# Attention outputs transposed eight units behind their head, the last four blocks between the first GLU steps

### Which function is being tuned?

```python
proj = layer_norm(x) @ w_in                # q, k, v, c_val, c_gate
for h in range(4):                          # differential attention, causal, ALiBi
    a = softmax(q0 k0 + bias) - lam * softmax(q1 k1 + bias)
    att[h] = rms_norm(a @ v[h], subln_g) * 0.8
glu = c_val * sigmoid(c_gate)
c = silu(group_norm(causal_depthwise_conv(glu, width 31))) @ w_pw + b_pw
x = layer_norm(ALPHA * x + concat(att, c) @ w_o)
x = layer_norm(ALPHA * x + cross_attention(x, mem) @ w_o_mem)
x = layer_norm(ALPHA * x + (silu(x @ w_gate) * (x @ w_up)) @ w_down)
```

### What was edited?

Four things change. The transposes of a head's outputs enter the plan 8 units behind the head's last unit instead of 4. Those of the last head, which stood at the end of phase A ahead of `gluh`, are issued after `gluh` and the first GLU step, in bank 0 instead of bank 7, and the wait for their copy ahead of phase B is gone. On VectorE `copy_out(u)` is issued before the piece copies `fill(u)` of the same unit. The memsets of the two spread buffers clear 4 columns of each of 4 rows instead of all 640.

```diff
@@ make_plan
-                if (J, hh) in LAST_OF and LAST_OF[J, hh] + 4 == u:
+                if (J, hh) in LAST_OF and LAST_OF[J, hh] + 8 == u:
                     pending.append(("ft", J, hh, 0, 1))
-            if J and LAST_OF[J - 1, 3] + 4 == u:
+            if J and LAST_OF[J - 1, 3] + 8 == u:
                 pending.append(("ft", J - 1, 3, 0, 1))
...
-    plan[NU] = pending + [("ft", NQT - 1, 3, 0, 1)]
+    assert not pending
+    plan[NU] = [("ft", NQT - 1, 3, 0, 1)]
...
-            _bk = 4 + _n0 % 4 if _u < 0 else 7
+            _bk = 4 + _n0 % 4 if _u < 0 else 0 if _u == NU else 7
@@ pool_phase_b
             for b in range(2):
-                h.memset(Xc[b], 0.0).then_inc(*T.pool_init.mark("xc"))
+                h.memset(Xc[b][:, :, 636:640], 0.0).then_inc(*T.pool_init.mark("xc"))
@@ pe_phase_b
             w.wait_ge(*T.act_p.at(LASTU))
             w.wait_ge(*T.dve_oc.at(4 * NQT - 1, 2))
-            w.wait_ge(*T.dve_ev.at("ft", NQT - 1, 3))
             for s in SCHED:
                 k = s[0]
+                if s == ("glu", 0, 1):
+
+                    for kd, a, b, p, n in PLAN[NU]:
+                        piece(kd, a, b, p, n)
                 take(s)
@@ pe_program
-            for kd, a, b, p, n in PLAN[NU]:
-                piece(kd, a, b, p, n)
-
-            pe_phase_b(h, w, mm)
+
+            pe_phase_b(h, w, mm, piece)
@@ dve_phase_a
                 if u < NU:
+                    copy_out(u)
                     fill(u)
-                    copy_out(u)
```

More of the change, by code:

```diff
@@ L767, in pool_phase_b, with pe_phase_b @@
                                         op0=ALU.mult, op1=ALU.add).then_inc(*T.pool_ln.mark("nmr", ck, li, tb))
-        def pe_phase_b(h, w, mm):
+        def pe_phase_b(h, w, mm, piece):
             def take(s):
```

### What does the profiler show before the change?

The page is one execution under the profiler, slowest core; times in us unless marked ns, Lnnn a source line. Parts: engine busy times, 40 slices in busy tenths (PEclk is TensorE's granted clock), DMA queues, the critical chain, the costliest instruction groups (busy, mean ns, idle before and its releaser), DMA issues.

```text
span 3272.7 us, 60591 instructions; the slowest of 8 cores (3256.9 to 3272.7 us)
## 1 busy us (share of the span) xinstructions
PE 2979.1 (91%) x22400; PEld 1510.7 (46%) x22400; DVE 1430.3 (44%) x2576; ACT 1536.2 (47%) x1701; POOL 373.4 (11%) x741
## 2 busy tenths in 40 slices
PE   6889898999999999999758999999999999999996
PEld 2344444445455555554424444444444444444442
DVE  4544433232322212122155547465574655647452
ACT  1456567778798898898522221222112221221220
POOL 1111111111100000000112001020110202101000
PEclk9999999999999999999979999999999999999998
DMA  6213545466320001121436566665666556666443
GB/s 153 72 49 57 94 75 96 64 94 93 66 61 11 19 16 40 56 75 41 159 99 190 160 204 188 216 196 184 202 218 202 182 193 208 206 208 203 154 171 110
DMA packets 207715, 416.11 MB, mean 127 GB/s; under 512 B 56386, under 2 KB 119490, under 8 KB 206404
## 3 DMA queue, kind: packets, MB, share of 16 engines
q1 hardware_dynamic: 150628, 352.50, 33.7%
q0 software_dynamic: 56800, 59.73, 11.5%
HBM read 403.78 MB, written 72.36 MB: 145 GB/s over the span
## 4 chain that ended last, share of the span: by engine, by line
PE 79%; DVE 8%; DMA 5%; issue 4%; POOL 1%; ACT 1%; DVEq 0%; SPq 0%; POOLq 0%; ACTq 0%
PE PS L1334 76%; DMA U<-gls 2%; DMA U<-wsf 2%; DMA U<-xkv 1%; PE PS L1344 1%; DVE U L1018 1%; PE PS L846 1%; DVE U L1599 1%; DMA xhs<-U 1%; POOL U L1282 1%; DVE U L1481 1%; DVE U L1037 1%; DVE U L1614 1%; DVE U L1605 0%; DVE U L1594 0%
## 5 line engine op out<-in xcount | busy, mean ns | idle before, releaser
L1334 PE MATMUL PS<-U 128*128 128x129 bf16 (+6 forms) x20976 | 2877.4, 311 | 121.9 <-DMA U<-gls 25.6
L1334 PEld LDWEIGHTS PS<-U 128*128 128x128 bf16 (+2 forms) x20976 | 1411.2, 98 | 1553.8 <-issue 702.4
L1698 ACT ACTIVATE U<-PS,U 128x1024 bf16<-128x1024 f32 (+3 forms) x1152 | 1150.1, 1044 | 281.3 <-PE PS L1334 264.2
L996 ACT ACTIVATE U<-PS 128x512 f32<-128x512 f32 x176 | 105.0, 597 | 447.8 <-PE PS L1334 447.8
L1131 DVE TENSOR_TENSOR U<-U,PS 128x512 bf16<-128x512 f32 x176 | 120.8, 687 | 239.6 <-PE PS L1334 235.8
L1011 DVE SCALAR_TENSOR_TENSOR U<-U,PS 128x512 f32<-128x512 f32 x192 | 125.5, 685 | 179.2 <-PE PS L1334 179.2
L1040 DVE SCALAR_TENSOR_TENSOR U<-U 128x1024 f32<-128x1024 f32 x128 | 164.4, 1284 | 13.9 <-DVE U L1037 0.5
L1037 DVE SCALAR_TENSOR_TENSOR U<-U 128x1024 f32<-128x1024 f32 x128 | 163.8, 1279 | 4.9 <-POOL U L759 4.9
L961 ACT ACTIVATE U<-U 128x1024 bf16<-128x1024 f32 x32 | 39.5, 1238 | 241.0 <-POOL U L766 241.0
L756 POOL TENSOR_SCALAR U<-U 128x1 f32<-128x1 f32 x96 | 21.4, 223 | 1041.6 <-DVE U L1023 1040.2
L1018 DVE BATCH_NORM_STATS2 U<-U 128x6 f32<-128x512 f32 x192 | 123.1, 683 | 5.2 <-DVE U L1011 1.2
(11 more groups left out here) (93 smaller groups left out, 1197.8 us busy)
## 6 DMA issues: line engine op xcount, KB each, us to landing
U<-wsf SPq DMA_DIRECT2D x256, 512.0 KB, 4.7
U<-wsm SPq DMA_DIRECT2D x128, 512.0 KB, 5.3
U<-xkv SPq DMA_DIRECT2D x92, 512.0 KB, 5.3
U<-rowp SPq DMA_DIRECT2D x56, 512.0 KB, 6.3
y<-U SPq DMA_DIRECT2D x32, 512.0 KB, 3.8
xs<-U SPq DMA_DIRECT2D x8, 1024.0 KB, 3.9
U<-xs SPq DMA_DIRECT2D x8, 1024.0 KB, 6.9
wsf<-w_gate POOLq DMA_DIRECT2D x11, 512.0 KB, 10.2
```

The costliest lines, as they stand in the source:

```text
L996: h.activation(out=sg[ft % 2], in_=REG[2 * (ft % 2)], func=AF.Silu).then_inc(*T.act_ffn.mark(a, ft))
L1334: return h.matmul(out, lhsT=lhsT, rhs=rhs, start=start, stop=stop, skip_group_check=True)
L1698: h.activation(out=Pt[u % 3][:, :, q0:512], in_=PSt[u % 2].rearrange("p (a b) -> p a b", a=2)[:, :, q0:512], func=AF.Exp, bias=btab[:, bco ...
```

### How fast was the old version?

| what | value |
|---|---|
| time, median of 3 (lowest, highest) | 3294.78 us (3290.19, 3300.06) |
| the profiled execution | 3274.28 us, span 3272.7 us (core 6) |
| PE busy | 2979.1 us (91%) |
| VectorE busy | 1430.3 us (44%) |
| ScalarE busy | 1536.2 us (47%), 1150.1 of it exponentials (L1698) |
| GpSimd busy | 373.4 us (11%) |
| granted TensorE clock, mean | 0.970 to 0.971 as median of each die |
| the chain that ended last | PE 79%, VectorE 8%, DMA 5%, issue 4% |

### What was expected?

PE, busy for 91% of the span, was taken to set the pace. Savings of 20.9 + 12 + 12 + 4 = 49 us, less about a third, left 33 us: 3262 us, likely between 3242 and 3286.

### Faster or slower?

The kernel now needs 1.1% less time.

| | before | changed |
|---|---|---|
| time, median of 9 | 3294.78 us | 3263.87 us, ratio 0.9887 (95% interval 0.9848 to 0.9926) |
| again, on another chip (medians) | 3280.86 us | 3231.56 us, ratio 0.9859 (0.9836 to 0.9882) |
| the profiled execution | 3274.28 us, span 3272.7 | 3242.45 us, span 3240.9 (core 4) |
| spans by core | 3256.9 to 3272.7 | cores 0 to 3: 3203.4 to 3216.9; cores 4 to 7: 3233.3 to 3240.9 |

The change makes the kernel 1.1% to 1.4% faster, 37 to 46 us. The medians are over all executions, also those in which one die ran at a lower clock, and the ratios with their intervals compare the executions without.

The account below looks back on a forecast made before the run.

Parts of the forecast that it names:

- PE sets the pace in phase A: Phase A: PE is busy for 91% of the span, so a removed wait for VectorE shortens the run nearly by its length.
- The transposes' wait for the scaled outputs: Output transposes in phase A: they waited 28.2 us; four units more cover all but the 7.3 us at its end, 20.9 us.
- their 25.7 us of waits for bank 7: Output transposes waiting for the previous piece's copy, mostly while VectorE combined the head: 12 us go, back-to-back adjacency stays.
- Copying a head's outputs ahead of the pieces on VectorE: A head's first output product waited 18.1 us for copied banks; copying ahead of piece copies and layer-norm statistics saves 12 us.
- A third of the sum: Of the 49 us, about a third returns as other pieces' bank 7 waits, their copies queued behind VectorE work: 33 us left.
- The boundary between attention and the rest of the layer: End of phase A: gluh starts 8 us earlier, but VectorE copies late transposes first, so the product at L1052 gains 4 us.
- the predicted saving of 33 us: Whole kernel: the 49 us of terms less about a third, giving 3262 us; chance 0.84 for faster by over 0.3%.
- The rival: Transposes at eight units meet more pieces in one bank, GLU chain starts no earlier: 3306 us; chance of slower 0.04.

### Why the time was right and its sum was not

The kernel became 1.1% to 1.4% faster (3294.78 to 3263.87 us, on a second chip 3280.86 to 3231.56), and the main cause is the four more units between a head's end and its transposes. Put alone into the kernel before they gave a ratio of 0.9876 (0.9858 to 0.9894); taken back alone from the change they left 3266.7 and 3272.0 us beside 3267.9 to 3278.2. They shorten phase A, the attention, from 1596.2 to 1560.8 us: PE (TensorE) waits less, and for less of the time behind its waits its clock is at half (1.2 GHz).

Point by point:

- PE sets the pace in phase A, so a wait that goes shortens the run nearly by its length: right, and less than the whole. In the last of the 8 query tiles waits of 12.1 us went, and 11.9 us of time with them once the clock is set apart; with the clock it was 17.6.
- The transposes' wait for the scaled outputs, 20.9 us ahead of the boundary, goes entirely: right, it is zero after.
- Of their 25.7 us of waits for bank 7, 12 go and mere adjacency stays: right in kind, small in size. 16 went, and 6.9 us of a third kind, behind the copies of the layer-norm transposes, that had not been counted. Every wait that was left is at most 1.1 us.
- Copying a head's outputs ahead of the pieces on VectorE is worth 12 us: wrong. Its wait did fall (18.1 to 8.5 us), but with the order put back alone the ratio is 0.9861 against 0.9859 and phase A ends 0.9 us later. VectorE works in program order and is stopped by loads of x for 5 to 6 us at a time; whichever copy is behind that is the one that PE waits for, before an output bank (8.03 us), now bank 7 (10.75 us).
- A third of the sum comes back as waits of other pieces in bank 7: right in kind, too small. The counted waits were 45 us and the net saving in waits was 21.3 us, a good half less. The two largest kinds of wait of the other pieces grew from 22.5 us to 34.4 with the eight units alone and to 40.8 with the whole change.
- The boundary between attention and the rest of the layer is worth 4 us, because VectorE must copy the late transposes before it takes the halo's GLU (gluh): the mechanism is as told, the halo's product came 4.6 us earlier and not 8. The size was too small: the first chunk's third silu came 6.0 us earlier and the end 8.9, counted from the last output copy, and with the late transposes alone put back they were 6.8 and 7.6 us later. The runs do not show where what goes beyond 4.6 us comes from.
- The clock was left out. It is the step that failed most. In the last tile of the kernel before, PE's four waits of 2.6 to 4.1 us were each followed by a stretch at half clock. With these waits filled with products whose result is thrown away, and the outputs no earlier, the half clock went and the tile was 5.7 us shorter, of the 17.6 us that the eight units gave it. In all of phase A the time at half clock fell from 107.1 to 60.6 us. At the last tile's price (5.7 us for 17.1 at half clock) this makes an estimated 15.5 us; what the waits leave of the 36.0 us is 14.7. Outside the last tile this share is a difference, not an experiment.

So it was partly luck that the predicted saving of 33 us lay near the measured one, 31 between the medians and 37 and 46 by the two ratios. Its errors had opposite directions: waits counted too high (29 us after the deduction, 21.3 measured), a clock that had not been counted at all (14.7), and a boundary that was too small (4, measured 8.9). On the second chip the sum is 13 us short. The rival was 3306 us, by more pieces that meet in bank 7 and a GLU chain that starts no earlier. The first half of its mechanism is there, in the waits of the other pieces that grew by 18 us, but not its size, and the chain did start earlier.

The Trainium skill ("TensorE: Matmul & The Clock Gate", Why this matters for your kernels) says that idle gaps of PE in mid-kernel bring its clock down to half. The trace agrees at the last transposes' wait inside the last tile, 4.10 us: the row behind it reads 0.50, and 1.00 where the wait was filled. Two shorter waits, 2.7 and 2.8 us, went either way: with the four units taken back alone from the change, half clock followed them on four cores and not on the other four.

### What carries over to other kernels?

Where PE is the limit, price each of its waits twice: its length, and the stretch behind it in which the granted clock reads 0.50, if the trace shows one. A wait for a short chain on another engine (here combine, square, power, scale) went away here by issuing the consumer four units later and nothing else. Count then the waits of the work that it meets there; here they took back a good part. Reordering the queue of an engine that is itself held up by a load only chooses who waits; look for what stops the engine before moving its instructions.

### What did the runs show of the hardware?

In the kernel before, waits of PE of 2.6 to 4.1 us, four in the last tile of 301.8 us, were each followed by a granted clock of 0.50 (1.2 GHz) for some microseconds, 17.1 us in all, at a cost of 5.7 us. Not every such wait is: with the transposes back at four units in the changed kernel, two of the same four waits (2.7 and 2.8 us) passed at 1.00 on cores 0 to 3, which had 10.2 us at half clock and a tile of 299.6 us against 301.7. Matmuls put into most of the waits (12.1 us became 1.7) kept the clock at 1.00 (2.4 GHz) through the whole tile, on all eight cores alike. The averages hide it: the page's PEclk row of the kernel before reads 9 in every slice of phase A.
